# 256-column products of the second layer at 96, 32, 48 and 64 words from stream to weight load

### What does this kernel compute?

```python
def second_block(x, ...):
    h = x
    for layer in range(2):
        hn = rms_norm(h, mix_norm_g[layer])
        mix = even_mixer(hn, ...) if layer % 2 == 0 else odd_mixer(hn, ...)   # both begin with hn @ w_in
        h = h + mix
        hn = rms_norm(h, ffn_norm_g[layer])
        h = h + conv_ffn(hn, ...)                                             # begins with hn @ w_up, 1024 x 5632
    return h
```

### What does the change do?

The places of `nh4`/`nl4` to `nh7`/`nl7` are moved by at most 80 words within their region. Nothing else is edited: the instructions, their order on each engine, the semaphores and the data are the same.

```diff
         halves_of = []
-        for n_, by in ((4, 16), (5, -16), (6, 16), (7, -16)):
+        for n_, by in ((4, 96), (5, -32), (6, 48), (7, -64)):
             block2 = Area(BLOCK2)
             block2.beside(HIGH_AT, by)
             halves_of.append((block2(f"nh{n_}", KD, T, dt=F32R), block2(f"nl{n_}", KD, T, dt=F32R)))
```

### What did one profiled run look like?

The page is one execution under the profiler, slowest core; times in us unless marked ns, Lnnn a source line. Parts: engine busy times, 40 slices in busy tenths (PEclk is TensorE's granted clock), DMA queues, the critical chain, the costliest instruction groups (busy, mean ns, idle before and its releaser), DMA issues.

```text
span 1661.8 us, 30280 instructions
## 1 busy us (share of the span) xinstructions
PE 1643.4 (99%) x12006; PEld 1536.2 (92%) x12006; DVE 1237.7 (74%) x1896; ACT 935.5 (56%) x1139; POOL 242.4 (15%) x333
## 2 busy tenths in 40 slices
PE   8999999999999999999999999999999999999999
PEld 8999999999999999988888888999999888899997
DVE  6875467999998666666767767887899565779974
ACT  7786565555555555554554554786655357565542
POOL 0000000004667767301101100000000000100000
PEclk9999999999999999999999999999999999999999
DMA  8444344776555555777777776633555544345553
GB/s 306 153 153 177 106 178 142 236 237 213 188 177 190 186 191 190 270 242 242 240 245 238 240 248 221 234 127 127 194 191 199 190 168 150 127 157 201 202 188 117
DMA packets 73804, 323.40 MB, mean 195 GB/s; under 512 B 8663, under 2 KB 9047, under 8 KB 55744
## 3 DMA queue, kind: packets, MB, share of 16 engines
q1 hardware_dynamic: 58736, 285.18, 50.4%
q0 software_dynamic: 5568, 19.38, 3.8%
q10 hardware_dynamic: 9360, 16.92, 2.7%
HBM read 303.62 MB, written 17.83 MB: 193 GB/s over the span
## 4 chain that ended last, share of the span: by engine, by line
PE 82%; DVE 12%; ACT 4%; issue 1%; DMA 0%; SPq 0%; ACTq 0%; DVEq 0%
PE bank L607 13%; PE bank L609 13%; PE bank L608 13%; PE bank L987 7%; PE bank L988 7%; PE bank L989 7%; PE bank L940 5%; PE bank L944 5%; PE bank L943 5%; DVE lo_u L2301 3%; PE bank L952 2%; DVE wlo L1916 2%; DVE oh L2312 2%; ACT whi L1352 1%; DVE pos L2198 1%
## 5 line engine op out<-in xcount | busy, mean ns | idle before, releaser
L1588 ACT ACTIVATE hi_u<-raw_u 128x1024 fp32r<-128x1024 f32 x256 | 271.9, 1062 | 276.4 <-PE bank L987 160.6
L1916 DVE TENSOR_TENSOR wlo<-raw,whi 128x2048 fp32r<-128x2048 f32 (+1 forms) x141 | 314.7, 2232 | 100.8 <-PE bank L607 77.9
L1352 ACT ACTIVATE whi<-raw 128x2048 fp32r<-128x2048 f32 x137 | 263.2, 1921 | 72.7 <-PE bank L607 69.6
L940 PE MATMUL bank<-xh,hi_u 128*128 128x256 f32 x1024 | 291.6, 285 | 1.3 <-DVE lo_u L2301 0.9
L2301 DVE TENSOR_TENSOR lo_u<-raw_u,hi_u 128x1024 fp32r<-128x1024 f32 x192 | 237.9, 1239 | 67.9 <-PE bank L940 61.6
L943 PE MATMUL bank<-xl,hi_u 128*128 128x256 f32 x1024 | 285.0, 278 | 0.0
L944 PE MATMUL bank<-xh,lo_u 128*128 128x256 f32 x1024 | 284.9, 278 | 0.0
L607 PE MATMUL bank<-nh,whi 128*128 128x256 f32 x904 | 251.7, 278 | 0.7 <-DVE wlo L1916 0.6
L608 PE MATMUL bank<-nl,whi 128*128 128x256 f32 x904 | 250.2, 277 | 0.0
L609 PE MATMUL bank<-nh,wlo 128*128 128x256 f32 x904 | 250.2, 277 | 0.0
L521 POOL TENSOR_SCALAR oh<-kept,sel_T 128x128 f32<-128x128 f32 x256 | 199.5, 795 | 249.2 <-ACT sel_T L1638 165.6
(11 more groups left out here) (417 smaller groups left out, 3353.8 us busy)
## 6 DMA issues: line engine op xcount, KB each, us to landing
raw<-in_weights SPq DMA_DIRECT2D x138, 1024.0 KB, 4.8
raw_u<-in_experts SPq DMA_DIRECT2D x256, 512.0 KB, 4.2
aside<-a_out ACTq DMA_DIRECT2D x64, 256.0 KB, 3.7
a_in<-aside POOLq DMA_DIRECT2D x64, 256.0 KB, 3.7
const<-in_const SPq DMA_DIRECT2D x1, 1409.0 KB, 9.0
const<-in_const POOLq DMA_DIRECT2D x1, 1409.0 KB, 7.2
h<-in_x SPq DMA_DIRECT2D x2, 512.0 KB, 5.2
raw<-in_weights SPq DMA_DIRECT2D x2, 512.0 KB, 7.9
```

The costliest lines, as they stand in the source:

```text
L940: mm = pe.matmul(out, w[0][:, kp], xh[:, k, :], start=(k == 0), stop=False)
L1352: a(A(whi[:, n % HIGH, :], raw[:, n % RAW, :], ACT.Copy), S("weights_hi"))
L1588: a(A(hi_u[:, u % HIGH_U, :], raw_u[:, u % RAW_U, :], ACT.Copy), S("unit_high"))
L1916: v(V.tensor_tensor(wlo[:, n % LOW, place], raw[:, n % RAW, place], whi[:, n % HIGH, place].bitcast(F32), ALU.subtract), S("weights_split" ...
```

### What were the times without the change?

| products | way round | columns | distance |
|---|---|---|---|
| first layer with `xh` as stream, keys of `memh` (`xk`), `xq`, `pq` | weights loaded | 256 | 16 |
| first layer with `xh` or `memh` as weight load (`w_v`, `w_o`, `xv`) | weights streamed | 256 | 112 |
| output products with `xmh` as weight load | weights streamed | 256 | 16 |
| experts down (`xh` streamed, `hi_u`, `lo_u` loaded) | weights loaded | 256 | 16 |
| experts up (`chi`, `clo` loaded, `hi_u`, `lo_u` streamed) | weights streamed | 512 | 0 |
| `even`, `up0`, `odd`, `up1` (`nh`, `nl`) | both | 256 | 16 |
| `down0`, `down1` (`gh`, `gl` loaded) | weights streamed | 512 | 0 |

### What happened to the run time?

The kernel now needs 0.68% more time.

The changed kernel takes 1677.99 us, the median of four runs (1677.84 to 1678.66), against 1668.22 us for the kernel before, also four runs (1668.05 to 1669.01): 9.8 us more, a ratio of 1.0068 over the single runs with a 95% interval from 1.0052 to 1.0084 (the two medians alone give 1.0059). The forecast was 1673.2 us with a range from 1664 to 1681 us. The time lies in the range and on the side that was forecast, but the excess is twice the forecast +4.9 us, and all four terms behind it came out too small.

What follows compares the result with a forecast made beforehand. The four stages were taken as bound by TensorE's step from product to product; terms even +0.7, up0 0, odd 0 and up1 +4.2 summed to +4.9 us on 1668.29, giving 1673.2 us, range 1664 to 1681 us.

Steps and rivals of the forecast that it cites:

- The distance has a say, with the start: All four stages: distance from stream to weight load, with the start after a break, decides between 113.3 and 117.8 ns steps.
- The pair of the earlier trace rows: Same four transposes break the stream twice: records of 276 ns behind the first (distance 16), 280 behind the second (distance 112).
- `up0`, 0 forecast: up0, 1056 products at distance 32: nearest distance with a row is 16, fast in this stage, so 0 us.
- `up1`, +4.2 forecast: up1 at distance 64: taken as slow in the 20 slots without a break (960 products), +4.2 us.
- the third level: Rival: two 4.4 ns steps instead of one at a long stage, +9.2 us, chance 0.05; or below 113.3 ns, 0.04.
- `even`, +0.7 forecast: even, 672 products at distance 96: slow share from 0.6 to 0.83, as at nearest distance 112, +0.7 us.
- `odd`, 0 forecast: odd, 600 products at distance 48: nearer to 16 than to 112, broken up by small products as before, 0 us.
- One of the two long stages slow, which one a guess: Likeliest case: one of up0 and up1 falls into the 117.8 ns step, +2 to +7 us, 1673.2 us, chance 0.37.
- the rival with a chance of 0.17: Both up0 and up1 fall into the 117.8 ns step: +8 to +12 us, up to 1680.3 us; chance 0.17.
- The 4.6 us between profile and runs: Whole kernel: runs stand 4.6 us above the profiled 1663.66 us, so +4.9 us was added to 1668.29 us.
- No gain below 113.3 ns: Split 256-column products: 113.3 ns looks like the cost of streaming, load wholly hidden, so no gain is given below it.
- The record's length as a sign: Four stages: mean record of 276 ns means the 113.3 ns step, 279 to 281 ns the 117.8 ns step.

### Why was the prediction right or wrong?

**What bounds the kernel: held.** The stages are bound by the step from product to product, at the same clock, and the other engines changed nothing.

**The distance has a say, with the start: held, with a correction.** The pair of the earlier trace rows pointed the right way. But at 16 words the lock behind a break can be fast or slow, so that pair was one draw of each distance, and thin ground.

**`up0`, 0 forecast, +5.5 us measured: failed.** The rule was "32 is nearest to 16", and it is worth nothing: 14 words gave 120.0 and 12 words gave 117.8 at best. What counts is the distance modulo 64 in pieces of 16, odd or even: 16, 48, 80 and 112 have a fast lock, 0, 32, 64 and 96 showed none. The rows that lay nearest could not speak for these products. Those of the earlier trace rows step by some 216 ns from start to start at 0 words as at 32, so they show no delay that hangs on the distance, which the prediction had allowed for; and the 512 columns of the earlier trace rows at 0 words lose nothing where 256 columns lose 6.67 ns.

**`up1`, +4.2 forecast, +6.9 measured: the direction held, the mechanism and the size failed.** The term was one draw of the slow lock of 4.4 ns behind one start. Measured are 6.67 ns a product in every long stretch at 64 words, whatever the start. This is the third level that the rivals held for unlikely.

**`even`, +0.7 forecast, +2.1 measured in steps: failed on the nearest row again.** 96 is not a mixture like 112: all its stretches stand at 118.67 ns.

**`odd`, 0 forecast, +1.0: failed.** 48 behaves as 112 does and not as 16, mostly in the slow lock.

**One of the two long stages slow, which one a guess: failed.** Both fell, as the rival with a chance of 0.17 had it, though by other levels than its 4.6 us each: 5.5 and 6.9 us.

**The 4.6 us between profile and runs: carried over where it should not have been.** The forecast added it to both kernels. In the changed kernel profile and runs agree, since three of its four stages have little left to draw. The likely reading is that the four first runs of before had one long stage in the slow lock; no trace of one of them shows it. From profile to profile the change costs 14.3 us (1663.66 to 1677.98), of which the terms had 4.9; the base for the changed kernel was 4.6 too high. So two errors partly cancelled: -9.4 us in the steps and +4.6 in the base leave the 4.8 us between 1673.2 and 1678.0. That the time lies in the range is owed to this and to a range of 17 us, not to the terms.

**No gain below 113.3 ns: held.** No long stretch of these split products was under it in any run. **The products outside the four stages keep their step: held**, 9.8 against 9.7 us lost.

**The record's length as a sign: held at 16 words, failed elsewhere.** By the steps `even` had a slow share of 0.5 and `odd` of 0.4 in the trace of before, where the lengths gave 0.6 and 0.4. But 281 ns belongs to 117.8 at 16 words, to 118.67 at 32 and to 118.33 at 8; 279 ns belongs to 117.8 at 48.

**The chances:** the parts named for "within" add up to about 0.32 (0.25, a little, half of 0.10) and not to 0.29. No term hangs on it.

The Trainium skill, "SBUF — State Buffer", section "Who interferes with whom", has TensorE read the moving operand and the weight load through two independent ports and never wait on anyone. By that rule the four numbers could not matter. Here they moved the step from 113.3 to as much as 120.0 ns with no other engine's work changed, so the measurement decides against taking the two ports as independent. The 107 ns of a weight load could not be put to the test: in `up0`, from 1190 to 1290 us, its records are 188 ns long before and after the change, longer than a step, so they overlap as those of the products do.

### What carries over to other kernels?

Where 256-column products run back to back and each brings its own weight load, take the distance from stream to weight load, modulo 64 words, for a tuning parameter, and measure it: here only odd multiples of 16 words reached the fast step, 16 and 80 more often than 48, and everything else lost 4 to 10 ns of 113. Read the step from start to start over a long stretch; the record's length and the engine's busy share hide it. And if such a stretch can fall into one of two steps, one profile is one draw: compare its time with the runs, and do not carry the difference over to a kernel that may not draw.

### What did the runs show of the hardware?

- **Two steps for the same products.** At 16 words a stretch runs at 113.33 or 117.78 ns, mostly up to the next break, at a granted clock of 1.00; once a single step of 120 ns stood between the two. At 2.4 GHz these are 272 and 282.7 cycles, 120.0 ns are 288: 16, 26.7 and 32 more than the 256 columns. Why the fast lock needs an odd multiple of 16 words was not settled. That stream and load meet in the same part of the memory at the other distances is a guess.
- **What stands ahead of a stretch matters.** One or three transposes ahead led to the slow lock, two or four to the fast, in every repeat of one execution and always in the same order; behind a wait, five led to either.
- **512 columns at 0 words do not suffer.** They ran at twice 113.3 ns, where 256 columns lose 6.67 ns each. No other distance was measured for them.
- The Trainium skill, "TensorE: Matmul & The Clock Gate", section "Back-to-back issue gap", has 262 cycles for 256 columns, for a product taken by itself, without a share for its weight load; by an estimate from that figure it is 109.2 ns at 2.4 GHz. The least that a long stretch of these products showed in any run here, each with its weight load, is 113.3.
